# Where the lower half of the expert sums leaves PSUM, in a one-core decoder layer with product-key experts

### What is the reference?

```python
u = expert_u[idx]                                  # 128 rows of 2048 for each token
act = gelu(einsum('thkd,td->thk', u, hb))
coef = gate * act
ffn = einsum('thk,thkd->td', coef, expert_v[idx])
...
x = x + gt2 * ffn                                  # x1 + gate2 * sums
y = rmsnorm(x, g_final)
```

### Which lines change?

Before, VectorE at slot 474 waits for the last tile of the lower half, multiplies the lower sums of the three blocks with the gate and adds them to x1, which had been loaded back over `h2` at slot 402. After the change ScalarE copies the lower sums out of PSUM as they are, at slot 481, into `h2`, which is free by then. x1 is loaded by SyncE after the last tile of all, into the place of the coefficient and table rings, and VectorE does gate and addition for both halves at the end, in pieces of 1024 columns.

```diff
-T_LOW = 474
+T_LOW = 481
-T_X1 = 402
+        x1_dense = [at(CB0 + D * b, D) for b in range(DENSE)]
 # TensorE
-                        pe.wait_ge(low_free, 2 * b)
+                        pe.wait_ge(low_free, b)
 # ScalarE, reload()
-                yield T_X1
-                act.wait_ge(u_done, GATHERED)
-                act.wait_ge(norm_h, 10)
-                act.wait_ge(x1a_stored, 32)
-                act.wait_ge(x1b_stored, 48)
-                for b in range(DENSE):
-                    act.dma_start(h2[b], x1_of[b]).then_inc(x1_back, 16)
                 yield T_KEPT
 # ScalarE, new
+            def keep_low():
+                yield T_LOW
+                act.wait_ge(u_done, GATHERED)
+                act.wait_ge(tile_used, N_LOW)
+                for b in range(DENSE):
+                    sums = ps[:, BANK[0, b]:BANK[0, b] + 2, :].rearrange("p a n -> p (a n)")
+                    A.copy(h2[b][:, 0:HALF], sums).then_inc(low_free, 1)
 # VectorE
-            def end_half(half, b):
-                for c in range(2):
-                    cols = slice(half * HALF + c * NC, half * HALF + (c + 1) * NC)
-                    sums = ps[:, BANK[half, b] + c, :]
+            def end_block(b):
+                for half in range(2):
+                    cols = slice(half * HALF, (half + 1) * HALF)
+                    sums = h2[b][:, cols] if half == 0 else ps[:, BANK[1, b]:BANK[1, b] + 2, :].rearrange("p a n -> p (a n)")
                     link(V.tensor_tensor(sums, sums, gate2_kept[:, cols], ALU.mult))
-                    ins = V.tensor_tensor(h2[b][:, cols], h2[b][:, cols], sums, ALU.add)
-                    if half == 0:
-                        ins.then_inc(low_free, 1)
-                    else:
-                        ins.then_inc(fin_x[0], 1)
-
-            def end_low():
-                yield T_LOW
-                dv.wait_ge(tile_used, N_LOW)
-                dv.wait_ge(x1_back, 48)
-                dv.wait_ge(kept_loaded, 32)
-                for b in range(DENSE):
-                    end_half(0, b)
+                    V.tensor_tensor(h2[b][:, cols], x1_dense[b][:, cols], sums, ALU.add).then_inc(fin_x[0], 1)
 # VectorE, end_high()
                     if b == 0:
+                        dv.wait_ge(low_free, DENSE)
                         dv.wait_ge(tile_used, len(TILES))
-                    end_half(1, b)
+                        dv.wait_ge(kept_loaded, 32)
+                        dv.wait_ge(x1_back, 48)
+                    end_block(b)
 # SyncE, behind its last tile load
+            sp.wait_ge(tile_used, len(TILES))
+            sp.wait_ge(x1a_stored, 32)
+            sp.wait_ge(x1b_stored, 48)
+            for b in range(DENSE):
+                sp.dma_start(x1_dense[b], x1_of[b]).then_inc(x1_back, 16)
```

More of the change, by code:

```diff
@@ L1065, in _ @@
             pe.wait_ge(add_done, END - GATHERED)
-            pe.wait_ge(low_free, 2 * DENSE)
+            pe.wait_ge(low_free, DENSE)
             pe.wait_ge(fin_sq[1], 2)
@@ L1492, in finish @@
                     else:
-                        act.wait_ge(low_free, 2 * DENSE)
+                        act.wait_ge(low_free, DENSE)
                     for i in range(2):
@@ L1509, in end_high @@
                         act.wait_ge(fin_sq[0], b - 1)
-                    square(b, 0, at(VD0 + D * (b % 2), D))
+                    square(b, 0, at(CB0 + D * (DENSE + b % 2), D))
                 yield T_HIGH + 4.0
@@ L1519, in _ @@
                         attention_b(), sample_keys(), sample_values(), project_out(), sqrts(7, T_NORM2 + 1.1),
-                        turns_b("h2b", h2_tb, T_NORM2 + 4.5), query_b(), build_dense(), reload(), end_high())
+                        turns_b("h2b", h2_tb, T_NORM2 + 4.5), query_b(), build_dense(), reload(), keep_low(), end_high())
             for s in range(END + LAG + 8):
@@ L2167, in end_high @@
                     scale_rows(b)
-            side = Side(choices(), gates(), norm1_b(), mix_b(), attention_b(), sample_scores(), project_out(), build_dense(), end_low(), end_high())
+            side = Side(choices(), gates(), norm1_b(), mix_b(), attention_b(), sample_scores(), project_out(), build_dense(), end_high())
             dv.wait_ge(norm_h, 4)
```

### What does the profiler show before the change?

One profiled execution on the slowest core, in us unless ns is written; L12 is line 12 of the kernel. 1 busy time (PEld: TensorE's weight loads), 2 busy tenths in 40 slices (PEclk: granted clock), 3 DMA queues, 4 the chain that ended last, 5 costly groups with the idle time before them and its releaser, 6 DMA issues.

```text
span 3777.4 us, 28728 instructions
## 1 busy us (share of the span) xinstructions
PE 3104.6 (82%) x9975; PEld 1850.8 (49%) x9975; DVE 2353.0 (62%) x3580; ACT 572.1 (15%) x1365; POOL 980.1 (26%) x779
## 2 busy tenths in 40 slices
PE   4899997979996668796885885359996589999996
PEld 1333443733343434333674553347773257777774
DVE  3110114889986854548777777877777838656653
ACT  0000111121111445402242000420000000000000
POOL 3000001234333421233313323333223314222220
PEclk8999998979998679897996997579998899999998
DMA  9999655889989799988989999889999989999993
GB/s 310 398 361 367 233 200 202 338 319 403 409 330 361 262 401 415 397 296 336 367 292 358 416 416 386 283 341 417 417 417 416 416 333 417 416 417 417 417 411 132
DMA packets 326129, 1344.80 MB, mean 356 GB/s; under 512 B 27625, under 2 KB 76777, under 8 KB 217593
## 3 DMA queue, kind: packets, MB, share of 16 engines
q0 software_dynamic: 106912, 749.72, 49.8%
q1 hardware_dynamic: 166090, 549.84, 37.9%
q10 hardware_dynamic: 52984, 43.42, 3.5%
HBM read 1303.07 MB, written 38.96 MB: 355 GB/s over the span
## 4 chain that ended last, share of the span: by engine, by line
PE 57%; DMA 20%; DVE 15%; issue 4%; ACT 3%; POOL 0%; SPq 0%; ACTq 0%; DVEq 0%; POOLq 0%
PE ps L1023 27%; PE ps L619 7%; DVE arena L2183 7%; DMA arena<-in_expert_u_dram,arena 6%; DMA arena<-in_expert_v_dram 5%; PE ps L778 4%; PE ps L828 4%; DMA arena<-in_cache_k_dram 3%; PE ps L710 3%; PE ps L577 2%; DMA arena<-in_w_ada_dram 2%; DMA arena<-in_w_in_dram 2%; PE ps L607 2%; PE ps L1015 2%; DMA arena<-in_w_out_dram 1%
## 5 line engine op out<-in xcount | busy, mean ns | idle before, releaser
L1023 PE MATMUL ps<-arena 128*128 128x512 f32 x3072 | 1384.4, 611 | 175.2 <-DMA arena<-in_expert_v_dram 116.1
L2183 DVE CUSTOM_DVE_ANT_0 arena<-arena 128x2048 f32<-128x2048 f32 x544 | 1241.7, 2290 | 315.3 <-DMA arena<-in_expert_u_dram,arena 309.5
L1023 PEld LDWEIGHTS ps<-arena 128*128 128x128 f32 x3072 | 943.6, 309 | 615.0 <-issue 270.9
L2448 POOL DMA_INDIRECT arena<-in_expert_u_dram,arena x544 | 760.6, 1398 | 1760.9 <-DVE arena L2183 1567.0
L2096 DVE SCALAR_TENSOR_TENSOR arena<-arena 128x2048 f32<-128x2048 f32 x158 | 371.6, 2352 | 205.3 <-issue 165.8
L828 PE MATMUL ps<-arena 128*128 128x512 f32 x896 | 409.4, 611 | 0.4 <-DVE arena L2027 0.2
L619 PE MATMUL ps<-arena 128*128 128x512 f32 x640 | 288.4, 604 | 9.5 <-DMA arena<-in_w_in_dram 9.5
L828 PEld LDWEIGHTS ps<-arena 128*128 128x128 f32 x896 | 169.7, 195 | 246.6 <-issue 240.1
L2448 POOL DMA_INDIRECT arena<-in_expert_v_dram,arena x160 | 176.7, 1105 | 410.5 <-DVE arena L2096 368.3
L577 PE MATMUL ps<-arena 128*128 128x128 f32 (+3 forms) x954 | 158.4, 319 | 151.7 <-DMA arena<-in_cache_k_dram 50.3
L577 PEld LDWEIGHTS ps<-arena 128*128 128x128 f32 (+3 forms) x954 | 128.0, 169 | 220.2 <-issue 67.7
(11 more groups left out here) (246 smaller groups left out, 1761.1 us busy)
## 6 DMA issues: line engine op xcount, KB each, us to landing
arena<-in_expert_v_dram SPq DMA_DIRECT2D x320, 512.0 KB
arena<-in_w_ada_dram SPq DMA_DIRECT2D x96, 1024.0 KB, 10.5
arena<-in_w_in_dram SPq DMA_DIRECT2D x80, 1024.0 KB, 8.2
arena<-in_w_query_dram SPq DMA_DIRECT2D x36, 1024.0 KB
arena<-dense_coefs SPq DMA_DIRECT2D x48, 768.0 KB
arena<-in_w_out_dram SPq DMA_DIRECT2D x32, 1024.0 KB, 5.1
dense_coefs<-arena ACTq DMA_DIRECT2D x12, 2048.0 KB, 20.4
arena<-in_cache_k_dram SPq DMA_DIRECT2D x24, 1024.0 KB
```

Source lines behind the costliest of these rows:

```text
L1023: ins = MM(ps[:, BANK[half, b] + c, :], weights, dense_v[m % V_DENSE][:, c * NC:(c + 1) * NC], start=(m == FIRST_TILE[half, b]), stop=(m = ...
L2183: V.tensor_tensor_reduce(out=u_slot[s % RING], in0=u_slot[s % RING], in1=h2[b], scale=1.0, scalar=0.0, op0=ALU.mult, op1=ALU.add, accum_ou ...
L2448: nc.gpsimd.indirect_dma_start(out=slot, out_offset=None, in_=table, in_offset=bass.IndirectOffsetOnAxis(ap=idx, axis=0),).then_inc(loaded ...
```

### How fast was the old version?

| what | value |
|---|---|
| time, median of 3 | 3790.84 us (3784.7 to 3790.84) |
| profiled execution | 3779.13 us, span 3777.4 us |
| TensorE busy | 3104.6 us (82%) |
| VectorE busy | 2353.0 us (62%) |
| ScalarE busy | 572.1 us (15%) |
| DMA moved | 1344.80 MB, mean 356 GB/s |
| chain of waits: L1023 on TensorE | 27% of the span |

### Faster or slower?

New time over old: 1.0152, so slower.

| | before | after |
|---|---|---|
| time, median | 3787.77 us (3780.0 to 3790.84) | 3844.90 us (3841.51 to 3848.73) |
| ratio to before | 1 | 1.0152 (95%: 1.0134 to 1.0170) |
| profiled execution, its span | 3779.13 us, 3777.4 us | 3841.51 us, 3839.8 us |
| DMA moved | 1344.80 MB | 1344.80 MB |

The change made the kernel 57 us slower by the medians, 62 us between the two profiled executions. Not a byte more is moved.

What follows compares the result with a forecast made beforehand. It took TensorE's tile multiplications as the bound, with DMA the limit before the hand-over between halves. Terms 52 - 5 + 6 = 53 us slower, shaded to 46, gave 3837 us, range 3808 to 3853.

Steps and rivals of the forecast that it cites:

- VectorE's 60.41 us wait at the hand-over protects the tiles: Before the first half's last tile, near 3083 us: VectorE's slot 474 stand kept gathers off queues while TensorE needed tiles.
- VectorE goes on to slot 486, until about 3108 us: Before the hand-over: VectorE runs 12 more slots, 7.15 us each, until it needs ScalarE's softmax gate.
- 52 us for the shared tiles: Before the hand-over: nearly all 19 fast tiles now share DMA with gathers, 18 x 2.88 = 52 us later.
- 5 us back for the early x1 load: The early reload of 3.1 MB leaves a saturated DMA stretch: at most 7.5 us back, counted as 5.
- 6 us more in the closing part, with the new x1 loads hidden: At the end: six 1024-wide pairs, 14.6 against 8.3 us, 6.3 more; x1 loads (7.5 us) fit behind sample rows.
- ScalarE's copies are hidden: ScalarE's copies of the lower sums hide behind six tiles of block 0.
- In the second half the tiles run without a gap: From the hand-over to 3743.7 us: TensorE busy 100 us in 100, so delaying the first half's last tile delays the end.
- The sum of 53 us shaded to 46: Whole kernel: 52 - 5 + 6 = 53 us slower, shaded to 46.

### Why was the prediction right, and the step that it missed?

The main cause: for the last 18 or 19 tiles of the lower half, TensorE has to share the DMA queues with VectorE's gathers, and a tile takes 4.67 us in place of 1.87 us. From 3022 to 3106 us the queues moved 23.93 MB for the gathers and 10.93 MB for the tiles. With VectorE's wait for the last lower tile put back at slot 474, and ScalarE's copies due at that slot too, the changed kernel took 3782.29 us against 3782.42 us of the kernel before, though ScalarE stood for 82.01 us. With the 24 gathers of twelve slots cut down to rows of 128 columns, and VectorE still busy for 27.66 of the 28 us before the hand-over, it took 3784.97 us against 3779.27 us of the kernel before; bytes and packets of those gathers fell together, so which of the two counts is not shown. The kernel before with nothing changed but the slot of that wait, 486 in place of 474, was as slow as the change: 3839.39 us.

Point by point:

- *VectorE's 60.41 us wait at the hand-over protects the tiles.* Right. By the slot at which VectorE stops (468, 474, 486), the stretch from the start of the third stage (the last coefficients are back from DRAM) to the last lower tile took 538.1, 568.5 and 618.4 us in the kernel before: 5.1 us a slot below 474 and 4.2 us a slot above it. A slot gathers 2.1 MB, which at 417 GB/s takes 5.0 us.
- *VectorE goes on to slot 486, until about 3108 us.* Right: it stands for 25.64 us up to 3133.57 us, so from 3107.9 us, for the softmax gate of ScalarE, which is itself held for 75.31 us.
- *52 us for the shared tiles, 5 us back for the early x1 load.* The hand-over came 47.5 us later (3083.0 to 3130.5), near the 47 us of the two terms, but by two errors that cancel: the stretch with the shared tiles grew by 48.9 us and not 52, and the load gave back 6.4 us of waiting, of which only 1.4 us were left in the profiled execution, as TensorE came to that wait 5.0 us later.
- *6 us more in the closing part, with the new x1 loads hidden.* Right, 6.6 us (33.7 to 40.3). The loads were only just hidden: the last one landed at 3809.4 us, and the sample rows were done at 3810.1 us. In the kernel with the gathers of short rows, which has the same late load, VectorE waited 1.05 us for it.
- *ScalarE's copies are hidden.* Right: TensorE's waits after the hand-over are all for tiles, none for the copies of 2.84 us.
- *In the second half the tiles run without a gap.* This step failed. It was taken from the trace of the kernel before, where TensorE came to the upper half with loaded tiles waiting. After the change the lower half ends starved, so the upper half begins with an empty ring: waits of 1.68, 3.93 and 1.53 us, and 16 records in 8.92 us, 0.56 us each, where later records at a granted clock of 1.00 take 0.43 us; TensorE had waited, and over the first 4.3 us of the 8.92 the granted clock was 0.60, then 1.00 again. The upper half took 669.0 us in place of 660.7, a term of 8.4 us that the sum did not have. With VectorE's wait put back at slot 474 it took 659.1 us.
- *The sum of 53 us shaded to 46.* The wrong way: the terms came to 62 us in the profiled execution and 57 us by the medians, inside the range but above the forecast. That the forecast time of 3837 us is only 8 us below the measured 3844.90, and not 11, is luck: it was counted from 3791 us, 3 us above the median of the kernel before.

The sharing itself is told by the Trainium skill, DMA: Bandwidth & Descriptors, section "Issuing engines are not separate DMA queues": transfers started by different engines run on the same 16 DMA engines and interleave. The traces agree: 414 to 417 GB/s in all in the shared stretches, whoever issues, so a byte gathered early is a byte that a tile waits for.

### What carries over to other kernels?

A long wait in the profile is only a loss if its engine is late at the end; here VectorE had 39.86 us to spare, and its stand gave TensorE the queues at the moment when DMA was TensorE's limit. Before removing a wait, ask which transfers the freed engine will start and who is short of bandwidth then. Such a wait is also a dial: begun six slots earlier it was worth 0.8% (ratio 0.9919), and then VectorE's slack at the end was nearly used up (3.76 us); a still longer one was not tried.

### What was not expected of the hardware?

- Two queues with work waiting take turns by packets, not by bytes. The DMA queues of the kernel after from 3022 to 3106 us (packets, MB, and the time of the packets as a share of 16 engines):

```profile
q0 software_dynamic: 3288, 23.93, 69.0%
q1 hardware_dynamic: 3288, 10.93, 32.5%
```

The gathers' queue (q0) and the tiles' queue (q1) got the same number of packets, 3288 each, and in its parts from 3022, 3050 and 3080 us on again 1091 and 1090, 1190 and 1190, 1007 and 1008. A packet of the gathers has 7.3 KB on average and one of the tiles 3.3 KB, so the tiles were left with 10.93 MB in 84 us, 130 of 415 GB/s. With VectorE's wait put back at slot 474 the tiles' queue alone had 9.96 MB in 30 us, 332 GB/s. The Trainium skill, DMA: Bandwidth & Descriptors, section "Queues, rings and completion order", says that each DMA engine goes round the queues that have work, packet by packet; the equal counts agree. Whether longer rows of the table would give the tiles a larger share was not tried.

- Gathers of 16 rows of 8 KB slowed the tiles more than their bytes can. In the changed kernel the 24 gathers of twelve slots were cut to 16 rows each; the single run took 3810.72 us. Its queues from 3032 to 3052 us:

```profile
q1 hardware_dynamic: 842, 2.78, 67.9%
q0 software_dynamic: 299, 1.43, 35.0%
```

The two moved 4.2 MB in 20 us, 211 GB/s, at a DMA share of 1.03; with the same 24 gathers cut to 128 rows of 512 bytes, which leave the same number of packets, 104224 on that queue over the program, the queues moved 359 GB/s from 3048 to 3076 us. So the number of packets alone is not the cause. Each packet took longer: by these rows (share times 16 engines times 20 us, divided by the packets) one of the tiles took 0.26 us and one of the gathers 0.37 us, against 0.13 and 0.28 us from 3022 to 3106 us in the kernel after. These are estimates. One difference between the two is that the gathers of 16 rows write to 16 partitions and those of short rows to all 128; whether that is the cause was not tried, and it stays open.
